# Pairwise score banks, a split first norm, and seven gather buffers beside three dense buffers in a transformer layer

**Profile.** How to read it: one execution, slowest core, us unless ns; L and a number is a source line. 1 busy time by engine, 2 the same in 40 slices (tenths; PEclk the granted TensorE clock), 3 DMA queues, 4 the chain that set the end, 5 groups by cost and what they waited for, 6 DMA issues and landing times.

```text
span 2085.6 us, 20482 instructions
## 1 busy us (share of the span) xinstructions
PE 1716.4 (82%) x7497; PEld 1385.8 (66%) x7497; DVE 1483.9 (71%) x2033; ACT 756.5 (36%) x1366; POOL 729.4 (35%) x528
## 2 busy tenths in 40 slices
PE   6999999999999998997878852342426999999991
PEld 5888777888888886886767751342425666666660
DVE  5555544554566645589989999999999566666668
ACT  5443545556554445200332236885644000000000
POOL 0000000000000000046556678768676444544455
PEclk9999999999999999998989985555556999999995
DMA  7554544655655554399989999999999999999999
GB/s 255 184 191 170 182 141 142 225 176 195 202 203 209 190 186 151 110 408 414 382 362 421 420 421 421 421 419 411 381 393 335 410 409 409 409 409 409 409 408 343
DMA packets 183635, 643.23 MB, mean 308 GB/s; under 512 B 21090, under 2 KB 21746, under 8 KB 149874
## 3 DMA queue, kind: packets, MB, share of 16 engines
q0 software_dynamic: 74944, 408.45, 48.6%
q1 hardware_dynamic: 108418, 233.42, 31.2%
q10 hardware_dynamic: 176, 0.07, 0.0%
HBM read 639.80 MB, written 2.10 MB: 308 GB/s over the span
## 4 chain that ended last, share of the span: by engine, by line
PE 45%; DMA 23%; DVE 16%; POOL 6%; ACT 5%; issue 4%; ACTq 0%; POOLq 0%; DVEq 0%
PE ps L1475 35%; DMA late<-in_peer_v,rope 18%; DVE late L1344 8%; POOL late L453 6%; PE ps L1719 4%; DVE resid L1432 2%; DMA late<-in_peer_u,mask 2%; DMA weight_ring<-in_w_peer_q 2%; ACT att L873 1%; PE ps L1699 1%; PE ps L1510 1%; ACT stage L873 1%; PE ps L1757 1%; ACT normed L829 1%; ACT att L880 1%
## 5 line engine op out<-in xcount | busy, mean ns | idle before, releaser
L1475 PE MATMUL ps<-weight_parts,rowsT_parts 128*128 128x512 f32 x3264 | 754.9, 391 | 1.4 <-DVE rowsT_parts L1205 1.4
L1475 PEld LDWEIGHTS ps<-weight_parts,rowsT_parts 128*128 128x128 f32 x3264 | 610.5, 188 | 129.3 <-issue 1.8
L943 DVE TENSOR_TENSOR weight_parts<-weight_ring,weight_parts 128x1024 fp32r<-128x1024 f32 x272 | 331.0, 1224 | 327.9 <-ACT weight_parts L503 326.8
L1804 PE MATMUL ps<-normed,late 128*128 128x512 f32 x1024 | 441.3, 594 | 0.7 <-ACT late L848 0.7
L503 ACT ACTIVATE weight_parts<-weight_ring 128x1024 fp32r<-128x1024 f32 x272 | 287.2, 1062 | 362.1 <-PE ps L1475 361.6
L1804 PEld LDWEIGHTS ps<-normed,late 128*128 128x128 f32 x1024 | 302.4, 295 | 139.2 <-issue 1.9
L1344 DVE CUSTOM_DVE_ANT_0 late<-late,normed 128x2048 f32<-128x2048 f32 x161 | 362.6, 2288 | 19.6 <-DMA late<-in_peer_u,expert_idx 14.2
L453 POOL DMA_INDIRECT late<-in_peer_v,rope x256 | 264.1, 1032 | 244.4 <-DVE resid L1432 225.5
L453 POOL DMA_INDIRECT late<-in_peer_u,expert_idx x128 | 206.8, 1615 | 241.9 <-DVEq L1282 96.5
L453 POOL DMA_INDIRECT late<-in_peer_u,mask x128 | 251.0, 1961 | 81.1 <-DVE tri L1344 47.5
L1432 DVE SCALAR_TENSOR_TENSOR resid<-late,head_v,resid 128x1024 f32<-128x1024 f32 x128 | 164.4, 1284 | 88.6 <-DMA late<-in_peer_v,rope 88.2
(11 more groups left out here) (250 smaller groups left out, 1275.2 us busy)
## 6 DMA issues: line engine op xcount, KB each, us to landing
weight_ring<-in_w_in SPq DMA_DIRECT2D x88, 1024.0 KB, 4.9
normed<-in_peer_v SPq DMA_DIRECT2D x128, 512.0 KB, 6.8
weight_ring<-in_w_out SPq DMA_DIRECT2D x16, 1024.0 KB, 5.0
weight_ring<-in_w_peer_q SPq DMA_DIRECT2D x13, 1024.0 KB, 17.2
weight_ring<-in_w_mkv SPq DMA_DIRECT2D x8, 1024.0 KB, 4.9
weight_ring<-in_w_fox_up SPq DMA_DIRECT2D x8, 1024.0 KB, 5.0
weight_ring<-in_w_ret_up SPq DMA_DIRECT2D x8, 1024.0 KB, 5.1
weight_ring<-in_w_mq SPq DMA_DIRECT2D x4, 1024.0 KB, 5.0
```

Source lines behind the costliest of these rows:

```text
L943: V.tensor_tensor(ws[:, 1, n % NRING], raw[:, n // 2 % NRING, n % 2 * KU:(n % 2 + 1) * KU], ws_hi[:, n % NRING], ALU.subtract).then_inc(lo ...
L1475: ins = T.matmul(ps[:, 2 * par + t, :], hTs[:, rp, k0 + KU * i + kk, t * P:(t + 1) * P], ws[:, wp, n % NRING, kk, :], start=i == 0 and kk ...
L1804: ins = T.matmul(ps[:, 2 * t + b, :], wide0[:, i // 64, :, i % 64] if t == 0 else wide1[:, :, i], vdense[i % NVD][:, b * CW:(b + 1) * CW], ...
```

**Timings so far.**

| what | value |
|---|---|
| median of 3 runs | 2081.47 us (2079.39 to 2083.41) |
| profiled execution | 2087.36 us, span 2085.6 us |
| TensorE matmul busy | 1716.4 us (82%) |
| VectorE busy | 1483.9 us (71%) |
| ScalarE busy | 756.5 us (36%) |
| GpSimd busy | 729.4 us (35%) |
| moved by DMA | 643.23 MB, mean 308 GB/s |
| chain that ended last | TensorE 45%, DMA 23%, VectorE 16% |

**Task.**

```python
def _rms(x, g):
    return x * lax.rsqrt(jnp.mean(x * x, axis=-1, keepdims=True) + EPS) * g

def _mixer_block(x, ln_g, w_in, ...):
    h = _rms(x, ln_g)
    proj = h @ w_in
    ...

def _peer_block(x, ln_g, w_q, sub_keys, peer_u, peer_v):
    h = _rms(x, ln_g)
    q = (h @ w_q).reshape(b, s_len, 8, 2, 128)
    sc = jnp.einsum('bshpd,hpkd->bshpk', q, sub_keys)     # 128 keys in each half
    s_top, i_top = lax.top_k(sc, 16)
    cand = s_top[..., 0, :, None] + s_top[..., 1, None, :]
    s_fin, pos = lax.top_k(cand.reshape(..., 256), 16)
    e_idx = ...                                           # 128 * i_top[0] + i_top[1] at pos
    gate = softmax(s_fin)
    act = jnp.einsum('tkd,td->tk', peer_u[e_idx], h)
    w = gate * gelu(act)
    return x + jnp.einsum('tk,tkd->td', w, peer_v[e_idx])
```

**Modification.** Three things are changed. The first norm: ScalarE squares token tile 0 and VectorE tile 1, and the scaled rows are made by column halves, with a semaphore for the left halves. The scores of token tile 0: from head 2 on, two heads share one bank of PSUM, and TensorE waits for other counts of scores read; slot 30 is no longer among TensorE's dot products. The V phase: the fourth 1024-column buffer of the normed rows holds gathered half rows in place of dense ones.

```diff
-NVG = 6
-NVD = 4
+NVG = 7
+NVD = 3
-ON_PE = list(range(30, SLOTS - 5, 3))
+ON_PE = list(range(33, SLOTS - 5, 3))
...
+def score_place(h):
+    return (h, 0) if h < 2 else (h // 2 % 2, h % 2 * 2 * NKEY)
...
-V_PACED = 18
+V_PACED = 19
...
+        vgath.append(hh[:, :, :].rearrange("p t d -> p (t d)")[:, 3 * HALF:4 * HALF])
...
+                elif n == 6:
+                    pool.wait_ge(dotted, direct(TT * SLOTS))
...
-            norm(0, xin, hh, x_in, (16, 16))
+            act.wait_ge(x_in[0], 16)
+            st.link(nc.scalar.activation(hh[:, 0, :], xin[:, 0, :], ACT.Square, accum_out=ss[:, 0, 0:1]))
+            for t in range(TT):
+                if t:
+                    act.wait_ge(norm_ss, 1)
+                nc.scalar.activation(rr[:, 0, t:t + 1], ss[:, 0, t:t + 1], ACT.Sqrt, bias=eps[:, :],
+                                     scale=1.0 / D).then_inc(norm_rms, 1)
...
-            norm(0, xin, hh)
+            dve.wait_ge(x_in[1], 16)
+            V.tensor_tensor_reduce(out=hh[:, 1, :], in0=xin[:, 1, :], in1=xin[:, 1, :], scale=1.0, scalar=0.0,
+                                   op0=ALU.mult, op1=ALU.add, accum_out=ss[:, 0, 1:2]).then_inc(norm_ss, 1)
+            for t in range(TT):
+                dve.wait_ge(norm_rms, t + 1)
+                st.link(V.reciprocal(rr[:, 0, t:t + 1], rr[:, 0, t:t + 1]))
+            for a, done in ((0, left_ready), (D // 2, norm_ready)):
+                for t in range(TT):
+                    V.tensor_scalar(hh[:, t, a:a + D // 2], xin[:, t, a:a + D // 2], rr[:, 0, t:t + 1], None,
+                                    ALU.mult).then_inc(done, 1)
...
-                    pick_keys(t, h0, [ps[:, M + q // 2, (q % 2) * NKEY:(q % 2 + 1) * NKEY] for q in range(4)])
+                    bank = score_place(h0)[0]
+                    pick_keys(t, h0, [ps[:, M + bank, q * NKEY:(q + 1) * NKEY] for q in range(4)])
...
-                    pe.wait_ge(norm_ready, 2 * n + 2)
+                    pe.wait_ge(norm_ready, 2 * n + 2) if n else pe.wait_ge(left_ready, 2)
                 for k in range(k0, k1):
+                    if n == 0 and k == KT // 2:
+                        pe.wait_ge(norm_ready, 2)
...
-                    pe.wait_ge(scores_read, h // 2 * 2)
+                    pe.wait_ge(scores_read, 2 if h < 6 else 4)
...
-                    b = half * NKEY
-                    ins = T.matmul(ps[:, M + 2 * t + h % 2, b:b + NKEY], qTp[q][:, t * P:(t + 1) * P], keysT[:, q, :], start=True, stop=True)
+                    bank, b = (2 + h % 2, 0) if t else score_place(h)
+                    b += half * NKEY
+                    ins = T.matmul(ps[:, M + bank, b:b + NKEY], qTp[q][:, t * P:(t + 1) * P], keysT[:, q, :], start=True, stop=True)
```

More of the change, by code:

```diff
@@ L268, in build @@
         chunk_ss, ss_summed = sem("chunk_ss"), sem("ss_summed")
+        left_ready = sem("left_ready")
         norm_ss, norm_rms, norm_ready = sem("norm_ss"), sem("norm_rms"), sem("norm_ready")
```

**Estimate beforehand.** The last stage was taken as bound by TensorE's dense multiplies and the DMA queues together. First norm -0.7, scores 0, row 30 +1 and last stage +0.5 us made about +1 us: 2082 us, range 2074 to 2095.

**After the run.** Change in run time: +0.59%.

The changed kernel takes 2096.95 us (median of 5 runs, 2093.98 to 2097.14), the kernel before beside it 2083.41 us (median). The ratio is 1.0059, with a 95% interval of 1.0047 to 1.0071: 12 us slower (0.0059 x 2083.41; 10 to 15 by the interval, in which the 13.5 us between the medians lie). One of the five executions of the kernel before took 2238.53 us, the other four 2079.39 to 2087.83; the ratios here compare fast executions alone. The range of the prediction ended at 2095.

The account below looks back on a forecast made before the run.

Parts of the forecast that it names:

- two limits side by side: Last stage: TensorE multiplies dense halves without a gap, 410.00 us busy in 410, while the DMA queues move 409 GB/s.
- a load has 6.9 us to land and the median is 6.8, so about half come late: Last stage, three dense buffers: about half the loads land late, 0.06 us a tile, 8 us over 128 tiles.
- dense would end near 2049 and the 33 us behind it: Last stage: dense ends near 2049 instead of 2041; 24 rows and the sums follow, 33 us, ending near 2083.
- the +0.5 us of the prediction's sum: Last stage as a whole, slower dense loads and the seventh gather buffer taken together: +0.5 us.
- The named way to the other side: Last stage: loads land in 7.2 us, dense ends near 2060, VectorE stands at row 232, 2094 us; slower overall: chance 0.35.
- seven gathers are worth 1 to 2 us at the end: End of last stage: a seventh buffer keeps more gathers in flight, gaining 1 to 2 us where VectorE waits.
- first norm -0.7 us: Kernel start: second sum of squares moves to idle VectorE, whose weight split begins about 15.2 instead of 15.83 us: -0.7 us.
- scores 0: Scores in pairs of a bank: TensorE waits there for weights and ScalarE's copies, not the picking of keys: 0 us.
- row 30 on VectorE +1 us: Row 30 moves from TensorE to nearly full VectorE: +2.2 us, less 0.3 for the diagonal read and 0.9 for gathers.

**Why the prediction was wrong: the direction of the forecast and the size of the dense delay.**

The prediction said 2082 us, no measurable change, with a range to 2095; measured were 2096.95 us, a ratio of 1.0059 (1.0047 to 1.0071), 12 us slower.

**Main cause.** With three dense buffers in place of four, TensorE waits for dense rows in 98 of 128 tiles, a tile takes 3.64 us instead of 3.45, and the dense stage, 441 us before, takes 466. VectorE's program order has the four dense sums ahead of gathered row 232 of 256; it stands there for 27.2 us, gives no gather buffer back, and the DMA share falls from 1.02 to 0.55. With the buffers put back to six and four and all else kept, the ratio to the kernel before was 1.0010; with the buffer change alone on the old kernel it was 1.0064. With the changed kernel's buffers kept and only the sums moved from row 232 to row 248, it took 2081.14 us, ratio 0.9983, at the same slow dense stage. The same move with six and four buffers left the ratio at 1.0010.

**Step: two limits side by side, TensorE's dense tiles and the queues at 409 GB/s.** Right as a reading of the kernel before. It held in the changed kernel too, where the queues still moved 409 GB/s in the middle of the stage: what TensorE's loads lost the gathers took, which brought VectorE to row 232 earlier, at 2030.8 instead of 2044.9 us, while the dense stage ended later. With the buffer change alone on the kernel before it was 2035.2, so some 10 of these 14 us are the buffers'. Both movements widen the wait. The prediction counted only the second one.

**Step: a load has 6.9 us to land and the median is 6.8, so about half come late, at 0.06 us a tile and 8 us in all.** This is the step that failed, by its size: 98 of 128 tiles waited, not half, and it measured 0.19 us a tile, 25 us in all ((465.5 us from the first to the last matmul + 0.6 - 441.3) / 128). The landings were as assumed, 6.8 us in the median. The 6.9 us were wrong: they run to the end of the tile before, but the weight load of the next tile, which reads the row, starts sooner. In the kernel before, the last weight load of the stage ends at 2040.29 us and the last matmul at 2041.02 (start and duration of each line added), so the weight loads run some 0.7 us ahead:

```profile
2019.83 21.19 PE L1804 MATMUL ps<-normed,late 128*128 128x512 f32 x49
2019.83 20.46 PEld L1804 LDWEIGHTS ps<-normed,late 128*128 128x128 f32 x48
```

That leaves about 6.2 us until the weight load has to wait (6.9 - 0.7, an estimate), and beside the gathers the shortest landing in the middle of the stage was 6.6 us. So one tile after another waits, and the few rows that came in time mostly follow a long wait of another tile:

```profile
1640.86 3.09 PEld L1832 LDWEIGHTS ps<-normed,late 128*128 128x128 f32 x8 [0.41 <-DMA normed<-in_peer_v]
1644.26 3.12 PEld L1832 LDWEIGHTS ps<-normed,late 128*128 128x128 f32 x8 [0.32 <-DMA normed<-in_peer_v]
1648.10 3.09 PEld L1832 LDWEIGHTS ps<-normed,late 128*128 128x128 f32 x8 [0.72 <-DMA normed<-in_peer_v]
1651.52 3.10 PEld L1832 LDWEIGHTS ps<-normed,late 128*128 128x128 f32 x8 [0.34 <-DMA normed<-in_peer_v]
```

The chain that ended last shows what such a wait costs. Here it runs through three of the longest loads, each from its issue to its landing:

```profile
1600.05 7.92 DMA normed<-in_peer_v
1607.97 0.04 issue
1608.01 10.69 PE ps L1832 x24
1618.70 0.02 issue
1618.71 8.00 DMA normed<-in_peer_v
1626.71 0.04 issue
1626.76 50.04 PE ps L1832 x112
1676.80 0.02 issue
1676.82 8.11 DMA normed<-in_peer_v
```

The three tiles behind the first load take 10.69 us, so the late one takes 3.8 us from its weight load on (10.69 - 2 x 3.45). One round of a buffer is then the landing, 3.8 us and 0.06 us of issue, and it lasts three tiles. With the median landing that is 10.7 us, 3.55 us a tile, about half of the loss (an estimate); the longer landings, up to 8.1 us, bring it to 3.64. They alone would not do it: 30 of 125 loads took longer than 6.9 us, and their excess adds up to 14 us, not 25. The Trainium skill (Perfetto Trace Analysis, Optimization Strategy) says that the same gap repeating on the engine that should be saturated can mean too few buffers for the next tile. By that, the trace agrees: the weight load stands 0.3 to 0.7 us ahead of one tile after another, and a fourth buffer ended all such waits.

**Step: dense would end near 2049 and the 33 us behind it would bring the end to about that of before.** The structure was right, two inputs were not. Dense ended near 2061 by the mis-sized 8 us. And the 33 us counted 24 rows at 1.28 us and the sums alone, while the kernel before took 40.7 us from the first sum to the end of the span, with VectorE's waits for gathered rows and the store of the result. By these 40.7 us a dense end at 2049 would already have cost some 4 us (2049 + 40.7 - 2085.6, an estimate), and not the +0.5 us of the prediction's sum. The changed kernel took 37 us there.

**The named way to the other side**, loads in 7.2 us beside seven gathers, a period of 3.6 us, dense ending near 2060, VectorE standing at row 232, 2094 us, has the course of what happened, given too small a chance. Its reason did not come true: the loads still landed in 6.8 us in the median, so that its number came out near by a landing time that no run showed.

**Step: seven gathers are worth 1 to 2 us at the end.** Right in kind, somewhat larger: with three dense buffers, six gather buffers took 2101.57 us and seven (on the kernel before, same comparison) 2097.29 us, ratios 1.0079 (1.0061 to 1.0096) and 1.0064 (1.0046 to 1.0083), whose intervals overlap. In their profiles it took 41.1 us from the first sum to the end with six gather buffers and 37.0 with seven; in the kernel before it took 40.7, in the changed one 37.0. The seventh gather did not hurt the dense loads: the median landing was 6.7 us with six and 6.8 with seven. The Trainium skill (DMA: Bandwidth & Descriptors, Queues, rings and completion order) says that each DMA engine takes turns between the queues it has work for. By that rule a deeper gather queue leaves the dense queue its turn, and these two medians agree.

**Step: first norm -0.7 us, scores 0, row 30 on VectorE +1 us.** Counted from ScalarE's first square, the split of the weights on VectorE begins 0.5 us earlier (5.47 instead of 5.98 us), in all six traces of kernels with the split norm; that the changed kernel's first projection began 1.1 us earlier (20.70 instead of 21.83 us) is for half x landing 0.58 us earlier in that execution. Little of it reaches the projection: its matmuls begin 11.98 us after that square in the kernel before, 11.43 us in the changed kernel, but 12.05 to 12.06 us in four of the six traces. What holds them there stays open. With the split norm and the paired scores alone, row 30 on TensorE and the old buffers, the kernel took 2082.88 us, ratio 1.0001 (0.9992 to 1.0011): no gain at the end can be measured. With row 30 on VectorE the ratio is 1.0010 (1.0001 to 1.0020), in line with about +1 to +2 us but not firmly apart from the former. The pieces were small, as forecast.

**What to carry to other kernels.**

A load in a ring of n buffers has n - 1 tile periods to land, less the time by which the engine's first use runs ahead (here the weight load, some 0.7 us ahead of the matmuls); compare that with the landings under the full load of both streams. When even the shortest landing is over it, as here with 6.6 against 6.2 us, nearly every tile is late. Before two streams that share a bandwidth are rebalanced, look for the place where one engine in program order waits for the slower one: the stream that gets faster arrives there earlier, the other later, and the wait grows from both sides. Moving that join later was worth 16 us here (ratio 0.9983 against 1.0059), and nothing where the join had no wait.

**What the runs showed of the hardware that was not expected.**

The slow dense stage is not a loss as long as both streams run: with the sums ahead of row 248, seven and three buffers kept the queues at 409 GB/s up to 2058 us, where with six and four the gathers, alone after the end of the dense stage, moved 352 GB/s. That run ended ahead of the kernel before by 0.17% (0.06 to 0.28), although TensorE finished some 20 us later. By this, queues that stay full to the end were worth more than TensorE's early end. How much of it the second stream gives and how much the seventh gather buffer was not separated.

The landing time of a dense load followed the presence of the gathers and not their depth. It was 6.7 us in the median with six gather buffers and 6.8 with seven, and a tile took 3.62 us with six and 3.62 to 3.64 with seven. And with no gathers issued at all, from 2032.71 us on, the last four loads landed in 3.5 to 4.4 us and TensorE did 64 matmuls in 27.87 us, 3.48 us a tile: in these eight tiles three buffers sufficed, as the dense stream came to have the queues for itself.
